# A mixture-of-experts stage: plain fp32 products in place of three products of split halves

## The chip, the cores and the metric

The kernel runs as one program on one core of a Trainium2 chip. The metric is the device time of one execution in microseconds (us); the time before is the median of three runs.

## The reference

Two attention layers, then two mixer layers on 256 tokens of width 1024, all in float32. The first mixer layer is followed by a dense feed-forward stage, the second by the expert stage that the change touches:

```python
def swiglu(x, w_gate, w_up, w_down):
    return (jax.nn.silu(x @ w_gate) * (x @ w_up)) @ w_down

def moe_swiglu(x, router_w, w_gate, w_up, w_down):
    logits = (x @ router_w).astype(jnp.float32)
    top_v, top_i = lax.top_k(logits, TOP_K)          # 2 of 8 experts
    gates = jax.nn.softmax(top_v, axis=-1)
    combine = jnp.sum(jax.nn.one_hot(top_i, N_EXPERTS) * gates[..., None], axis=-2)
    y = jnp.zeros_like(x)
    for e in range(N_EXPERTS):
        y = y + combine[..., e:e + 1] * swiglu(x, w_gate[e], w_up[e], w_down[e])
    return y
```

Each expert has two weight matrices of 1024 x 3584 and one of 3584 x 1024. A residual sum and a layer norm end the kernel.

## The kernel before, in words

All stages ahead of the experts (attention, mixers, dense feed-forward) are untouched by the change. Their products are partly plain fp32 (lines 700, 987, 1032, 1183: operands in plain fp32 tiles) and partly of split halves (the dense stage).

The expert stage works through items. An item is one expert with up to 128 of its tokens; an expert with more than 128 tokens gets a second item, and here there are eight items (112 issues each of gate, up and down pieces, 14 each per item). `items` holds the number of items and the expert of each; every engine reads it into a register and runs a `Fori` loop.

Per item:

- PE gathers the item's tokens, transposed, out of `x` with a 0/1 matrix `pick` (`gather`, line 1225: 16 plain fp32 products of 128 columns, into banks 4 and 5). DVE writes them as a high half `xe_hi` and a remainder `xe_lo`, both fp32r (`evacuate`, lines 2243 and 2245).
- The weights come in pieces of 1 MB, 128 partitions x 2048 numbers: 28 gate and up pieces (`NPIECE_UP`), then 14 down pieces, 42 in all (`NPIECE`). SP loads a piece (`load_piece`, line 666) as soon as PE is through with the piece seven ahead of it (`MOE_RING` = 7, semaphore `piece_used`).
- Each piece is split: ACT copies it to fp32r (`piece_hi`, the copy of line 1334), then POOL (even pieces, line 1698) or DVE (odd pieces, line 2258) subtracts that copy from the raw piece (`piece_lo`).
- PE takes seven parts `q` of 512 hidden columns (`NQ` = 7). For each it makes a gate and an up result: 8 steps of k, and in each three fp32r products of 128x128 by 512 columns: high x high (line 1289), high x low (1290), low x high (1291). ACT makes the silu (line 1600), DVE multiplies it by the up result (line 2266), PE transposes the hidden part (`turn_hidden`, line 1267), ACT and DVE write `he_hi` and `he_lo` (line 2271).
- After all seven parts come the 14 down pieces, two steps of k in each, again three fp32r products per output half (line 1304), all into banks 6 and 7.
- ACT copies banks 6 and 7 to `ye`; PE gathers the next item's tokens, then sends `ye` back to its tokens (the scatter, line 1315: 4 plain fp32 products of 512 columns, weighted by `pickT`), and transposes the next weights (`turn_picks`, line 1232); DVE adds the four results to `total` (line 2279).

So one item has 168 triples of products: 112 for gate and up (7 parts x 2 sides x 8 steps), 56 for down (28 steps x 2 halves). The order of work is written out by hand, one program per engine, tied by semaphores. After the last item come the statistics and the norm of `total` (lines 1735 to 1744), and the store (line 684).

## Time and profile before

| | |
|---|---|
| median of 3 runs | 2534.45 us (2527.3 to 2594.1) |
| profiled execution | 2534.83 us |
| its span, first to last instruction | 2533.0 us |
| mean granted TensorE clock | 0.927 of full speed |
| PE busy | 2230.7 us (88%) |
| POOL busy | 1416.7 us (56%) |
| DVE busy | 1696.7 us (67%) |
| ACT busy | 984.1 us (39%) |
| read from HBM | 499.96 MB, 198 GB/s over the span |

PE is TensorE's product, PEld its weight load (which may overlap), DVE VectorE, ACT ScalarE, POOL GpSimd, SP the engine that issues the DMAs. A row of products shows how many records stand in it. A plain fp32 product leaves two records, an fp32r product one: the 16 products of `gather` are 32 records and the 4 of the scatter are 8. Records of successive products overlap in the profile, since each lasts to its modelled end; the distance from one start to the next is what a product takes of PE's time. The clock is given as a share of full speed, 1.00 for 2.4 GHz and 0.50 for 1.2 GHz.

### The profile page before, as it was taken

How to read it: one execution, taken by the hardware profiler on the slowest of the kernel's cores; microseconds unless marked ns; L12 is line 12 of the kernel's file. 1: busy time of each engine (PE TensorE's matmuls, PEld its weight loads, DVE VectorE, ACT ScalarE, POOL GpSimd, SP SyncE). 2: the span in 40 equal slices, each digit the busy share in tenths (PEclk: the TensorE clock that was granted, in tenths of full speed). 3: DMA queues.
4: the chain of work that ended last, by engine and by line, in shares of the span. 5: the costliest groups of instructions: out<-in, count | busy, mean ns of one | idle time of the engine just before them, and what ended most of it. 6: DMA issues, size and time to landing. Idle time of an engine off the chain costs nothing.

```text
span 2533.0 us, 27077 instructions
## 1 busy us (share of the span) xinstructions
PE 2230.7 (88%) x10330; PEld 1724.9 (68%) x10330; DVE 1696.7 (67%) x1566; ACT 984.1 (39%) x1067; POOL 1416.7 (56%) x402
## 2 busy tenths in 40 slices
PE   4999989999968799986878989898888989889896
PEld 3785656765758499875856767676677767777675
DVE  3234622435395323049538989999898999999898
ACT  0112411112122233211226646565664646566463
POOL 0001400000262278625208979899897989989795
PEclk9886889959988899988889999999999999999999
DMA  8251423511440255443006879798787979878793
GB/s 300 82 202 67 148 91 113 185 39 62 153 133 1 67 172 178 150 153 133 1 34 222 315 268 324 280 316 318 277 318 270 322 264 332 315 279 317 277 320 132
DMA packets 238542, 502.07 MB, mean 198 GB/s; under 512 B 11242, under 2 KB 52866, under 8 KB 238338
## 3 DMA queue, kind: packets, MB, share of 16 engines
q1 hardware_dynamic: 238466, 501.03, 56.4%
q8 instruction: 51, 0.84, 0.1%
q14 instruction: 25, 0.20, 0.0%
HBM read 499.96 MB, written 1.05 MB: 198 GB/s over the span
## 4 chain that ended last, share of the span: by engine, by line
PE 37%; POOL 29%; issue 20%; DVE 10%; ACT 1%; DMA 0%; POOLq 0%; SPq 0%; DVEq 0%; ACTq 0%
POOL ring_r L1698 26%; PE bank L700 6%; PE bank L888 5%; DVE cacc L2025 4%; PE bank L1007 3%; POOL ring_r L1686 3%; PE bank L1032 2%; PE bank L1183 2%; PE bank L707 2%; PE bank L839 2%; PE bank L987 2%; DVE qkv L2044 2%; PE bank L1213 1%; PE bank L954 1%; PE bank L1199 1%
## 5 line engine op out<-in xcount | busy, mean ns | idle before, releaser
L1698 POOL TENSOR_TENSOR ring_r<-ring,more_his 128x2048 fp32r<-128x2048 f32 x96 | 629.2, 6572 | 33.6 <-ACT more_his L1334 33.6
L2258 DVE TENSOR_TENSOR ring_r<-ring,more_his 128x2048 fp32r<-128x2048 f32 x96 | 564.1, 5882 | 3.9 <-ACT more_his L1334 3.9
L1698 POOL TENSOR_TENSOR ring_r<-ring,ring_r 128x2048 fp32r<-128x2048 f32 x72 | 445.5, 6202 | 137.2 <-ACT ring_r L1334 137.2
L2258 DVE TENSOR_TENSOR ring_r<-ring,ring_r 128x2048 fp32r<-128x2048 f32 x72 | 431.6, 5995 | 13.7 <-ACT ring_r L1334 13.5
L1334 ACT ACTIVATE more_his<-ring 128x2048 fp32r<-128x2048 f32 x192 | 358.9, 1908 | 27.9 <-DMA ring<-in_moe_w_down_dram 27.9
L1290 PE MATMUL bank<-ring_r,xe_hi 128*128 128x512 f32 x896 | 354.3, 395 | 0.0
L1334 ACT ACTIVATE ring_r<-ring 128x2048 fp32r<-128x2048 f32 x144 | 268.0, 1908 | 3.8 <-DVE items L2225 3.8
L1289 PE MATMUL bank<-more_his,xe_hi 128*128 128x512 f32 x512 | 205.0, 400 | 30.5 <-POOL ring_r L1698 28.8
L1686 POOL TENSOR_TENSOR ring_r<-ring,ff_hi 128x2048 fp32r<-128x2048 f32 (+1 forms) x34 | 156.9, 4639 | 93.3 <-ACT ff_hi L1334 93.3
L1289 PE MATMUL bank<-ring_r,xe_hi 128*128 128x512 f32 x384 | 159.8, 416 | 49.1 <-DVE ring_r L2258 27.6
L1304 PE MATMUL bank<-ring_r,he_hi 128*128 128x512 f32 x640 | 184.9, 394 | 17.5 <-POOL ring_r L1698 17.5
L1291 PE MATMUL bank<-more_his,xe_lo 128*128 128x512 f32 x512 | 199.7, 390 | 0.0
L1290 PEld LDWEIGHTS bank<-ring_r,xe_hi 128*128 128x128 f32 x896 | 171.2, 191 | 33.1
L700 PE MATMUL bank<-uT,ring 128*128 128x256 f32 (+3 forms) x640 | 153.4, 403 | 2.8 <-ACT uT L1352 2.8
L1291 PE MATMUL bank<-ring_r,xe_lo 128*128 128x512 f32 x384 | 154.0, 401 | 0.0
L1304 PEld LDWEIGHTS bank<-ring_r,he_hi 128*128 128x128 f32 x640 | 118.3, 188 | 50.3 <-POOL ring_r L1698 26.2
L1032 PE MATMUL bank<-uT,ring 128*128 128x256 f32 x640 | 146.7, 394 | 2.0 <-ACT uT L1334 2.0
L700 PEld LDWEIGHTS bank<-uT,ring 128*128 128x128 f32 (+3 forms) x640 | 121.6, 192 | 34.9 <-issue 9.1
L1032 PEld LDWEIGHTS bank<-uT,ring 128*128 128x128 f32 x640 | 126.8, 199 | 21.2 <-issue 2.7
L1289 PEld LDWEIGHTS bank<-more_his,xe_hi 128*128 128x128 f32 x512 | 96.0, 188 | 65.9 <-POOL ring_r L1698 44.6
L1289 PEld LDWEIGHTS bank<-ring_r,xe_hi 128*128 128x128 f32 x384 | 74.7, 195 | 78.0 <-DVE ring_r L2258 31.0
L1715 DVE TENSOR_TENSOR pT<-bank,const 128x512 f32<-128x512 f32 (+3 forms) x16 | 8.3, 519 | 173.8 <-PE bank L727 173.8
(409 smaller groups left out, 3853.3 us busy)
## 6 DMA issues: line engine op xcount, KB each, us to landing
ring<-in_moe_w_gate_dram SPq DMA_DIRECT2D x112, 1024.0 KB, 5.1
ring<-in_moe_w_up_dram SPq DMA_DIRECT2D x112, 1024.0 KB, 5.1
ring<-in_moe_w_down_dram SPq DMA_DIRECT2D x112, 1024.0 KB, 4.9
ring<-in_w_in_dram SPq DMA_DIRECT2D x16, 2048.0 KB, 8.2
ring<-in_w_ada_dram SPq DMA_DIRECT2D x12, 2048.0 KB, 8.1
ring<-in_w_out_dram SPq DMA_DIRECT2D x8, 2048.0 KB, 7.8
ring<-in_w_in_dram SPq DMA_DIRECT2D x10, 1536.0 KB, 6.7
ring<-in_ffn_w_gate_dram SPq DMA_DIRECT2D x11, 1024.0 KB, 5.3
```

The lines of the kernel that those rows point to most:

```text
L700: last = mm(b[0:n, to:to + T], w[:, k, a:a + n], uT[:, k, :], start=(k == 0), stop=(k == KD - 1))
L888: ins = mm(o, w, m, start=first[0], stop=False, skip_group_check=True)
L1032: last = mm(b[:, f * T:(f + 1) * T], w[:, k, a:a + P], uT[:, k, :], start=(k == 0), stop=(k == KD - 1))
L1289: mm(b[:, :], xe_hi[:, k, :], hi[:, kk, :], start=(k == 0), stop=False)
L1290: mm(b[:, :], xe_hi[:, k, :], lo[:, kk, :], start=False, stop=False)
L1291: last = mm(b[:, :], xe_lo[:, k, :], hi[:, kk, :], start=False, stop=(k == KD - 1))
L1304: last = mm(bank[6 + c][:, :], a[:, k, :], w[:, kk, 512 * c:512 * c + 512], start=(k == 0 and a is he_hi and w is hi), stop=(k == KE - 1 a ...
L1334: return go(out, in_, ACT.Copy, scale=scale)
L1686: nc.gpsimd.tensor_tensor(lo[:, part, :], w[:, part, :], hi[:, part, :].bitcast(fp32), ALU.subtract)\
L1698: nc.gpsimd.tensor_tensor(piece_lo(p), piece_raw(p), piece_hi(p).bitcast(fp32), ALU.subtract).then_inc(S("lo_even"), 1)
L2025: ins = stt(cacc[:, f, :], src, w, cacc[:, f, :], ALU.mult, ALU.add)
L2258: tt(piece_lo(p), piece_raw(p), piece_hi(p).bitcast(fp32), ALU.subtract).then_inc(S("lo_odd"), 1)
```

## The change

The experts' weights are no longer split. PE multiplies plain fp32 `xe` and `he` by the raw pieces, one product where there were three. ACT's piece copies and the subtractions of POOL and DVE go, and with them the `fp32r` tiles; POOL has nothing left to do in this stage. The room is used for 14 raw pieces in place of 7 (`RAWS`).

The pieces come in a new order, as one stream over all items: a chunk of six pieces has two gate, two up and two down pieces, the down pieces of the part before. The first chunk (j = -2) has no down pieces. The work of one item thus runs into that of the next: chunk j = 5 of an item turns the last hidden part, gathers the next item's tokens, does the last down pieces, and then the next item's first gate and up pieces; chunk 6 holds the scatter. Two chunks stand ahead of the loop, the loop has seven chunks per pass and `more` = items - 1 passes, and five chunks and the last down pieces stand behind it. ACT now writes `xe` and `he` (two copies per gather, one per part); DVE keeps the product with the silu, the picks and the sums. The bank of the turned picks changes from 6 to 5, and the two banks of the turned hidden part become one.

```diff
 PIECE = SLOT // 2
-NPIECE_UP = 4 * NQ
-NPIECE = NPIECE_UP + D_FE // 256
-MOE_RING = 7
+NPIECE = 6 * NQ
+RAWS = 14
+HEAD, BODY_FROM = 10, RAWS
 FAR = 1e4
+
+
+def chunk_at(j):
+
+    return {-2: 0, -1: 4}.get(j, HEAD + 6 * j)
+
+
+def piece_of(s):
+
+    if s < 4:
+        return "gu"[s // 2], 0, 0, s % 2
+    j, r = (s - 4) // 6 - 1, (s - 4) % 6
+    if j % NQ == 5:
+        r = (r + 4) % 6
+    q = j + 2
+    if r < 4:
+        return "gu"[r // 2], q // NQ, q % NQ, r % 2
+    return "d", (q - 1) // NQ, (q - 1) % NQ, r % 2
...
+        more_raw = sb("more_raw", [P, RAWS - 2 * RING, PIECE])
+        xe, he = sb("xe", [P, KD, P]), sb("he", [P, 4, P])
+        hse = uT[:, 0:4, :].rearrange("p k t -> p (k t)").rearrange("p (a f) -> p a f", a=2)
+        ht = uT[:, 4:6, :].rearrange("p k t -> p (k t)")
...
+        def piece_raw(s):
+
+            j = s % RAWS
             if j < 2 * RING:
-                flat = memory[:, (first_ring + j // 2) % RING, j % 2 * PIECE:(j % 2 + 1) * PIECE]
+                flat = ring[:, (first_ring + j // 2) % RING, j % 2 * PIECE:(j % 2 + 1) * PIECE]
             else:
-                flat = more_his[:, j - 2 * RING, :]
-            return flat.rearrange("p (k n) -> p k n", n=FE_PART if p < NPIECE_UP else D)
...
+                flat = more_raw[:, j - 2 * RING, :]
+            return flat.rearrange("p (k n) -> p k n", n=D if piece_of(s)[0] == "d" else FE_PART)
...
+            for s in range(RAWS):
+                if s < 2 * RING:
+                    slot_free(sp, loads[len(loads) - RING + s // 2][0])
+                elif s == 2 * RING:
                     norm_rows(sp, NORMS - 1, A["ln_ffn_g_2"][1], A["ln_ffn_b_2"][1])
+                load_piece(s, bass.ds(0, 1))
             sp.wait_ge(S("items_ready"), 1)
-            nitems = sp.value_load(items[0:1, 4 * NE:4 * NE + 1], min_val=NE, max_val=2 * NE - 1)
-            with sp.Fori(1, nitems) as n:
-                e = sp.value_load(items[0:1, bass.ds(n + 2 * NE, 1)], min_val=0, max_val=NE - 1)
-                for p in range(NPIECE):
-                    sp.wait_ge(S("piece_used"), n * NPIECE + (p - MOE_RING + 1))
-                    load_piece(p, bass.ds(e, 1))
+            more = sp.value_load(items[0:1, 4 * NE:4 * NE + 1], min_val=NE - 1, max_val=2 * NE - 2)
+
+            with sp.Fori(0, more) as n:
+                e = [sp.value_load(items[0:1, bass.ds(n + (2 * NE + after), 1)], min_val=0, max_val=NE - 1) for after in range(2)]
+                for s in range(RAWS, RAWS + NPIECE):
+                    sp.wait_ge(S("piece_used"), n * NPIECE + (s - RAWS + 1))
+                    load_piece(s, bass.ds(e[piece_of(s)[1]], 1))
+            e = sp.value_load(items[0:1, bass.ds(more + 2 * NE, 1)], min_val=0, max_val=NE - 1)
+            for s in range(RAWS, HEAD + 32):
+                sp.wait_ge(S("piece_used"), more * NPIECE + (s - RAWS + 1))
+                load_piece(s, bass.ds(e, 1))
...
-            def gather():
+            def gather(half):
+
+                for f in range(4):
+                    for i in range(NT):
+                        last = mm(bank[5 - half][:, f * P:(f + 1) * P], x[:, i, (4 * half + f) * P:(4 * half + f + 1) * P],
+                                  pick[:, i, :], start=(i == 0), stop=(i == NT - 1))
+                last.then_inc(S("gathered"), 1)
+
+            def turn_picks():
+
+                for i in range(NT):
+                    last = nc.tensor.transpose(bank[5][:, i * P:(i + 1) * P], pickc[:, i, :], C("ident"))
+                last.then_inc(S("picks_full"), 1)
+
+            def turn_hidden(g):
+
+                pe.wait_ge(S("hidden"), g + 1)
+                for f in range(4):
+                    last = nc.tensor.transpose(bank[4][:, f * P:(f + 1) * P], ht[:, f * P:(f + 1) * P], C("ident"))
+                last.then_inc(S("hidden_turned"), 1)
+
+            def scatter(n, at, b):
+
+                mm(bank[b][:, :], pickT[:, at // 2, :], ye[:, 512 * (at % 2):512 * (at % 2) + 512], start=True, stop=True)\
+                    .then_inc(S("scattered"), 1)
+
+            def piece_here(n, s):
+
+                pe.wait_ge(piece_loaded[s % RAWS], n * (16 * NPIECE // RAWS) + 16 * (s // RAWS + 1))
+                return piece_raw(s)
+
+            def up_pieces(n, s0, b):
...
-                    for f in range(4):
-                        for i in range(NT):
-                            last = mm(bank[4 + half][:, f * P:(f + 1) * P], x[:, i, (4 * half + f) * P:(4 * half + f + 1) * P],
-                                      pick[:, i, :], start=(i == 0), stop=(i == NT - 1))
-                    last.then_inc(S("gathered"), 1)
-
-            def turn_picks():
-
-                for i in range(NT):
-                    last = nc.tensor.transpose(bank[6][:, i * P:(i + 1) * P], pickc[:, i, :], C("ident"))
-                last.then_inc(S("picks_full"), 1)
+                    w = piece_here(n, s0 + half)
+                    for kk in range(4):
+                        k = 4 * half + kk
+                        last = mm(bank[b][:, :], xe[:, k, :], w[:, kk, :], start=(k == 0), stop=(k == KD - 1))
+                    last.then_inc(S("piece_used"), 1)
+
+            def down_pieces(n, g, s0):
+
+                pe.wait_ge(S("he_ready"), g + 1)
+                for half in range(2):
+                    q = piece_of(s0 + half)[2]
+                    w = piece_here(n, s0 + half)
+                    for kk in range(2):
+                        k = 2 * half + kk
+                        for c in range(2):
+                            last = mm(bank[6 + c][:, :], he[:, k, :], w[:, kk, 512 * c:512 * c + 512],
+                                      start=(q == 0 and k == 0), stop=(q == NQ - 1 and k == 3))
+                    last.then_inc(S("piece_used"), 1)
+
+            def chunk(n, j):
+
+                s0, q, g = chunk_at(j), (j + 2) % NQ, n * NQ + (j + 2)
+                b = 2 * (q % 2)
+                if j == 0:
+                    pe.wait_ge(S("acc_added"), n * 4 + 4)
+                if j == 5:
+                    turn_hidden(g - 1)
+                    pe.wait_ge(S("picks_copied"), n + 1)
+                    pe.wait_ge(S("picked"), n + 2)
+                    gather(0)
+                    pe.wait_ge(S("he_ready"), g)
+                    gather(1)
+                    down_pieces(n, g - 1, s0)
+                    s0 += 2
+                if q == 0:
+                    pe.wait_ge(S("xe_ready"), n * 2 + (4 if j == 5 else 2))
+                up_pieces(n, s0, b)
+                if j > -2 and j != 5:
+                    turn_hidden(g - 1)
+                if j == 0:
+                    turn_picks()
+                if j == 6:
+                    pe.wait_ge(S("ye_copied"), n + 1)
+                    for at, to in enumerate((5, 0, 1)):
+                        scatter(n, at, to)
+                up_pieces(n, s0 + 2, b + 1)
+                if j == 6:
+                    pe.wait_ge(S("acc_added"), n * 4 + 5)
+                    scatter(n, 3, 5)
+                if j > -2 and j != 5:
+                    down_pieces(n, g - 1, s0 + 4)
 
             def experts():
...
+                more = pe.value_load(items[0:1, 4 * NE:4 * NE + 1], min_val=NE - 1, max_val=2 * NE - 2)
+                chunk(0, -2)
+                chunk(0, -1)
+                with pe.Fori(0, more) as n:
+                    for j in range(NQ):
+                        chunk(n, j)
+                n = more
+                for j in range(5):
+                    chunk(n, j)
+                turn_hidden(n * NQ + 6)
+                down_pieces(n, n * NQ + 6, chunk_at(5))
+                pe.wait_ge(S("ye_copied"), n + 1)
+                for at in range(4):
+                    scatter(n, at, at)
...
+                def gathered_copy(m):
+
+                    for half in range(2):
+                        act.wait_ge(S("gathered"), m * 2 + (half + 1))
+                        copy(xe[:, 4 * half:4 * half + 4, :], bank[5 - half][:, :].rearrange("p (f s) -> p f s", f=4))\
+                            .then_inc(S("xe_ready"), 1)
+
+                def hidden_copy(g):
+
+                    act.wait_ge(S("hidden_turned"), g + 1)
+                    copy(he[:, :, :], bank[4][:, :].rearrange("p (f s) -> p f s", f=4)).then_inc(S("he_ready"), 1)
+
+                def gate_silu(n, j):
+
+                    q = (j + 2) % NQ
+                    act.wait_ge(S("piece_used"), n * NPIECE + (chunk_at(j) + (4 if j == 5 else 2)))
+                    go(hse[:, q % 2, :], bank[2 * (q % 2)][:, :], ACT.Silu).then_inc(S("gate_silu"), 1)
+
+                def copy_out(n):
+
+                    act.wait_ge(S("piece_used"), n * NPIECE + (chunk_at(5) + 2))
                     copy(ye[:, 0:512], bank[6][:, :])
                     copy(ye[:, 512:D], bank[7][:, :]).then_inc(S("ye_copied"), 1)
+
+                def chunk(n, j):
+
+                    g = n * NQ + (j + 2)
+                    if j == 5:
+                        hidden_copy(g - 1)
+                        gathered_copy(n + 1)
+                        copy_out(n)
+                    gate_silu(n, j)
+                    if j > -2 and j != 5:
+                        hidden_copy(g - 1)
+                    if j == 0:
+                        act.wait_ge(S("picks_full"), n + 1)
+                        copy(pickT[:, :, :], bank[5][:, 0:NT * P].rearrange("p (i s) -> p i s", i=NT)).then_inc(S("picks_copied"), 1)
+
+                gathered_copy(0)
+                chunk(0, -2)
+                chunk(0, -1)
+                with act.Fori(0, more) as n:
+                    for j in range(NQ):
+                        chunk(n, j)
+                n = more
+                for j in range(5):
+                    chunk(n, j)
+                hidden_copy(n * NQ + 6)
+                act.wait_ge(S("piece_used"), n * NPIECE + NPIECE)
+                copy(ye[:, 0:512], bank[6][:, :])
+                copy(ye[:, 512:D], bank[7][:, :]).then_inc(S("ye_copied"), 1)
                 norm_scale(NORMS - 1)
 
...
-            nitems = pool.value_load(items[0:1, 4 * NE:4 * NE + 1], min_val=NE, max_val=2 * NE - 1)
-            with pool.Fori(0, nitems) as n:
-                for p in range(0, NPIECE, 2):
-                    pool.wait_ge(S("hi_ready"), n * NPIECE + (p + 1))
...
+                def gated(n, g, j):
+
+                    q = (j + 2) % NQ
+                    dve.wait_ge(S("gate_silu"), g + 1)
+                    dve.wait_ge(S("piece_used"), n * NPIECE + (chunk_at(j) + (6 if j == 5 else 4)))
+                    tt(ht[:, :], bank[2 * (q % 2) + 1][:, :], hse[:, q % 2, :], ALU.mult).then_inc(S("hidden"), 1)
+
+                def add_out(n, at, b):
+
+                    part = total[:, at // 2, 512 * (at % 2):512 * (at % 2) + 512]
+                    dve.wait_ge(S("scattered"), n * 4 + (at + 1))
+                    dve.wait_ge(S("acc_added"), n * 4 + (at + 1))
+                    tt(part, part, bank[b][:, :], ALU.add).then_inc(S("acc_added"), 1)
+
+                def chunk(n, j, last_item=False):
+
+                    g = n * NQ + (j + 2)
+                    if j > -2:
+                        gated(n, g - 1, j - 1)
+                    if j == 1 and not last_item:
+                        dve.wait_ge(S("picks_full"), n + 1)
+                        pick_tokens(n + 1)
+                    if j == 6:
+                        for at, b in enumerate((5, 0, 1)):
+                            add_out(n, at, b)
+                        add_out(n, 3, 5)
 
```

## Rows read from the trace of the kernel before

**Rows 1.** The page: busy time by engine, and the chain that ended last.

```profile
...
PE 2230.7 (88%) x10330; PEld 1724.9 (68%) x10330; DVE 1696.7 (67%) x1566; ACT 984.1 (39%) x1067; POOL 1416.7 (56%) x402
...
PE 37%; POOL 29%; issue 20%; DVE 10%; ACT 1%; DMA 0%; POOLq 0%; SPq 0%; DVEq 0%; ACTq 0%
POOL ring_r L1698 26%; PE bank L700 6%; PE bank L888 5%; DVE cacc L2025 4%; PE bank L1007 3%; POOL ring_r L1686 3%; PE bank L1032 2%; PE bank L1183 2%; PE bank L707 2%; PE bank L839 2%; PE bank L987 2%; DVE qkv L2044 2%; PE bank L1213 1%; PE bank L954 1%; PE bank L1199 1%
...
```

**Rows 2.** Busy time in stretches; two of the eight items.

```profile
...
core 0: us, PE busy (x) PEld busy (x) DVE busy (x) ACT busy (x) POOL busy (x), PEclk, DMA share, GB/s
...
1492.00:1638.00 146.00, 131.29 (x571) 102.76 (x570) 135.82 (x48) 84.64 (x60) 131.74 (x22) 0.98 0.85 302
1638.00:1784.00 146.00, 131.41 (x574) 102.97 (x574) 137.09 (x47) 85.44 (x58) 133.01 (x21) 0.99 0.85 302
...
```

**Rows 3.** Groups of instructions in the expert loop, shapes apart.

```profile
...
L1698 POOL TENSOR_TENSOR ring_r<-ring,more_his 128x2048 fp32r<-128x2048 f32 x96 | 629.2, 6572 | 33.6 <-ACT more_his L1334 33.6
L2258 DVE TENSOR_TENSOR ring_r<-ring,more_his 128x2048 fp32r<-128x2048 f32 x96 | 564.1, 5882 | 3.9 <-ACT more_his L1334 3.9
...
L1334 ACT ACTIVATE more_his<-ring 128x2048 fp32r<-128x2048 f32 x192 | 358.9, 1908 | 27.9 <-DMA ring<-in_moe_w_down_dram 27.9
...
L1267 PE MATMUL bank<-const,uT 128*128 128x128 f32 x224 | 33.5, 272 | 0.0
...
```

**Rows 4.** Timeline of PE between two items: start, length, engine, line, [idle before].

```profile
...
1482.81 3.73 PE L1225 MATMUL bank<-pick,x 128*128 128x128 f32 x32
1486.38 3.60 PE L1315 MATMUL bank<-ye,pickT 128*128 128x512 f32 x8
1489.82 0.38 PE L1232 MATMUL bank<-const,pickc 128*128 128x128 f32 x2
1490.59 0.50 PE L1289 MATMUL bank<-ring_r,xe_hi 128*128 128x512 f32 x1 [0.39 <-POOL ring_r L1698]
1490.93 0.40 PE L1290 MATMUL bank<-ring_r,xe_hi 128*128 128x512 f32 x1
...
1493.21 0.39 PE L1291 MATMUL bank<-ring_r,xe_lo 128*128 128x512 f32 x1
1497.29 0.80 PE L1289 MATMUL bank<-ring_r,xe_hi 128*128 128x512 f32 x1 [3.69 <-DVE ring_r L2258]
...
```

**Rows 5.** Timeline of PE, plain fp32 products of line 1183.

```profile
...
1290.65 22.91 PE L1183 MATMUL bank<-ring,uT 128*128 128x512 f32 x53
```

**Rows 6.** The same of line 987.

```profile
...
324.83 15.61 PE L987 MATMUL bank<-ring,uT 128*128 128x512 f32 x36
```

**Rows 7.** Timeline of PE, one turn of the hidden part.

```profile
...
2451.16 0.60 PE L1267 MATMUL bank<-const,uT 128*128 128x128 f32 x4
```

**Rows 8.** Timeline of PE, a stretch of products of 8 columns.

```profile
...
1121.69 5.00 PE L1048 MATMUL bank<-wba,uT 128*128 128x8 f32 x32
...
```

**Rows 9.** Single microseconds: granted clock and DMA rate.

```profile
...
1485.00:1486.00 1.00, 1.00 (x11) 1.00 (x11) 0.97 (x2) 1.00 (x2) 0.03 (x1) 1.00 1.00 369
...
1125.00:1126.00 1.00, 1.00 (x6) 1.00 (x6) 0.00 (x0) 0.00 (x0) 0.90 (x2) 0.50 1.01 395
1129.00:1130.00 1.00, 1.00 (x4) 0.82 (x3) 1.00 (x3) 0.20 (x1) 0.92 (x2) 0.50 0.00 0
...
```

**Rows 10.** Timeline of all engines, the end.

```profile
...
2510.64 3.73 PE L1225 MATMUL bank<-pick,x 128*128 128x128 f32 x32
2510.84 1.09 ACT L1334 ACTIVATE ye<-bank 128x512 f32<-128x512 f32 x2 [15.59 <-PE bank L1304]
...
2514.22 3.60 PE L1315 MATMUL bank<-ye,pickT 128*128 128x512 f32 x8
...
2527.64 0.40 SPq L684 DMA_DIRECT2D out_dram<-x  x1
```

**Rows 11.** Timeline of all engines, start of the expert loop.

```profile
...
1338.23 5.78 PE L1225 MATMUL bank<-pick,x 128*128 128x128 f32 x32 [4.51 <-DVE pickc L2233]
...
1345.70 0.49 PE L1289 MATMUL bank<-ring_r,xe_hi 128*128 128x512 f32 x1 [1.47 <-DVE xe_lo L2245]
...
```

165 lines of the change are left out of this document (27 added, 138 removed).

## The prediction

> **What bounds the kernel now.** I read the page first [rows 1]: PE is busy 88% of the span, yet the chain that ended last runs for 26% of it through one POOL line, 1698, the subtraction that makes the low halves. An engine at 88% is thus not what sets the pace of the expert stage. Next the stretches, one item each [rows 2]: in 146 us POOL is busy 132 us, DVE 136, PE 131, ACT 85, and the DMA share is 0.85. Then the groups by shape [rows 3]: a low half costs POOL 6.57 us and DVE 5.88 us, and each has 21 of the 42 pieces of an item. For POOL that is 138 us, plus the stop at the end of an item. PE's product groups show the other side: at line 1304 PE sat idle before its products until POOL delivered.
>
> How much PE idles is worked out from distances between starts, since the length of a record (390 ns) overlaps the next. In [rows 4] the fp32r products from 1490.93 to 1493.21 are 11 records, so 10 distances: 0.228 us each. The loop's 4032 of them take 919 us. The hidden turns are 4 records in 0.60 us, each 0.27 long, so 0.11 apart and 0.44 per turn [rows 7]; 56 turns make 24.6. From the starts in [rows 4] a gather is 3.57 us and a scatter 3.44, seven each between the first and the last item: 25.0 and 24.1. Seven turned picks at 0.22 make 1.5. Together 994 us of work. The loop lasts from 1345.70 to 2510.64 [rows 10, 11], 1164.9 us. So PE idles about 171 us there, 21 per item. That idle time is all that the removal of the splits can give; if PE gets more new work than that, the kernel gets slower.
>
> **The products.** Per item 504 fp32r products go and 168 plain fp32 products of 512 columns come. Their price stands in the same trace, with an activation tile as the stationary side and raw weights streaming, as in the new code. Line 1183: 53 records in 22.91 us, the last 0.59 long, so 22.32 over 52 distances, 0.4292 per record [rows 5]. Line 987: 36 records in 15.61 us, 15.02 over 35, 0.4291 [rows 6]. The scatter, in the expert loop itself, has 8 records in 3.60: 3.01 over 7, 0.430 [rows 4]. Two records make a product, so it costs 0.858 us; the three fp32r products that it replaces cost 0.684. All 1344 products take 1153.4 us where 4032 took 919: PE gets 234 us of new work. For the bounds I take 0.853 and 0.863, half a per cent either way (-7 and +7 us).
>
> **What stays beside them on PE.** Turns 24.6, seven gathers 25.0, seven scatters 24.1. Picks are now turned eight times: 1.8. At each loop end PE stood still for 0.39 us before the next item's first product [rows 4]; that row names POOL, so it is at most the branch, and I keep 0.4 for each of seven passes: 2.8.
>
> **What is taken away.** ACT's copies (1.91 us each), the subtractions on POOL and DVE [rows 3], the writes of `xe_lo` and `he_lo`: none is on PE, and their whole worth is the idle time above. ACT keeps per chunk one silu and one copy, DVE one product: some 2 us of work in a chunk of 20.
>
> **Waits that the new order adds or moves.** PE waits in front of each turn for silu and product of the part before. Between the last up product of that part and its turn stand four down steps (8 products, 6.9 us) and the first side of the next part (another 6.9). The product on DVE is one instruction behind the last up piece, so it is hidden. The copy to `he` has the second side, 6.9 us, as cover. In chunk 5 the turn stands after the down pieces alone, still 6.9 us; the copies of the gathered tokens lie under the last down pieces, and the copy of banks 6 and 7 under the next gate products. Behind each of these waits everything on PE is queued, so if the cover failed in all 56 parts, some 2.3 us each (product, turn, copy and hand-overs) would cost 129 us. Once it does fail: after the very last up piece nothing is left to do but that chain. I take 2.5 us, between 1.5 and 4.
>
> **Loads.** SP issues the same 336 pieces, each now waiting for the piece fourteen ahead. Nothing else is queued there until the store. An item is 44.0 MB; at 154 us that asks for 286 GB/s, while the loop draws 302 now [rows 2], and single microseconds show 369 to 395 [rows 9]. Even at 302 an item's loads take 146 us, so PE is late, not DMA: 0 us.
>
> **Start and end.** The first product waits no longer for two DVE writes per half but for one ACT copy, 0.6 us after the gather that ends at 1344.0: start at 1344.9 in place of 1345.70 [rows 11], -0.8. Seven pieces lay there by then already. Of the seven added ones the last four stand on SP behind the norm's rows, and so behind the end of the mixer; PE reads them first in the third chunk, ten pieces or 34 us after its start. DVE's four scalings into `total` now stand behind its first product with a silu; PE asks for them in the third chunk too. Nothing is late by this. At the end the gather of a ninth item, 3.6 us from 2510.64, falls away. ACT's copies to `ye` end at 2511.93, so the scatter starts some 2.1 us earlier than at 2514.22 [rows 10]; from there to the store nothing changes: -2.1.
>
> **Sum.** New loop: 1153.4 + 24.6 + 25.0 + 24.1 + 1.8 + 2.8 + 2.5 = 1234.2 us against 1164.9, +69.3. With -0.8 and -2.1 the kernel is 66.4 us longer. The profiled execution took 2534.83 us (span 2533.0, 1.8 around it), practically the median of 2534.45. That gives 2601 us, 2.6% slower. 2% of this kernel is 51 us, about what a measurement can tell from no change. The forecast's own range, from the bounds of the products, the last chain and the loop ends, is 2592 to 2612.
>
> **The clock.** The items run at a granted clock of 0.98 to 0.99 [rows 2], the rest of the loss coming after idle stretches such as the 3.69 us at 1497.29 [rows 4]. Those vanish, so I take full speed. One row speaks against it: after 5 us of products of 8 columns [rows 8] the clock stood at 0.50, with PE busy all through the microseconds at 1125 and 1129 [rows 9]. The gather with its 128 columns did not do that: 1.00 at 1485 [rows 9].
> The Trainium skill says in TensorE: Matmul & The Clock Gate, section Part 1, that activity releases the throttle and that it returns when PE idles. By that rule a PE without gaps loses nothing at the gather, and 2601 stands; the microsecond at 1125 was without gaps and yet at 1.2 GHz, and a case like it is the first rival.
>
> **Rivals.**
> *Half clock around the gather.* Turn, gather and turned picks are narrow products in a row, now without a scatter behind them. If they did as the 8 columns, the wide products behind would run at half speed for some 7 us (the two microseconds at 0.50 lie four apart, with a little on either side), losing 3.5 per pass: 7 x 3.5 = 24 us, 2626. For it: rows 8 and 9; against it: the microsecond at 1485.
>
> *A price per piece.* The first product behind a wait takes 0.34 us to the next start in place of 0.228 [rows 4]. If the new stream paid those 0.11 us at each of 336 pieces, that were 37 us: 2638. Against it: that product had truly waited for a signal, and the stretch of line 1183 has its 53 records at one distance although three results end in it and each begins with a wait [rows 5].
>
> *Fewer passes: the other side.* The new product could cost less than 0.858. If the two records of a product shared a pass, so that it took three fourths of the time (0.644 us), the stage would be 1344 x 0.214 = 288 us shorter: 2313. It decides from 0.809 us per product on (66.4 / 1344 below mine), there the kernel breaks even. For it: where two products in a row use the same stationary tile, as in the down pieces, something could be saved. Against it: the scatter has just such pairs, and its distance is the same 0.430 [rows 4].
> The Trainium skill gives, in FP8 and Floating Point Precision, section TensorE Precision Notes, "True FP32: 4 passes through PE array". An estimate from it, four times 512 columns at 2.4 GHz, is 0.853 us, which would make the products 1147 us and leaves this rival no room.
>
> *A sum too long.* The 81 us beside the products would have to shrink by 16 for the result to come within 2%. That could be if the turns or the loop ends hid under other work: 2580.
>
> **Chances.** Forecast 0.71; half clock 0.08; a price per piece 0.10; a sum too long 0.08; fewer passes 0.03. So faster 0.03, within 2% 0.08, slower 0.89. The range leaves out the two cases below it and most of what lies above the price per piece: 2588 to 2636.
>
> **What would show it.** In the profile after, POOL has no row in the expert stage and ACT and DVE are busy below 15% of it; an item lasts 154 to 155 us; PE is busy through every stretch at a clock of 1.00, and its products there are x2688 records at a distance of 0.429; the DMA rate is near 286 GB/s. PE waits before a turn or a down piece would show a cover that failed, PE waiting for a load would show DMA as the bound. A distance well below 0.429, or an item under 149 us, would make the prediction wrong.

## The result, and the profile after

| | before | after |
|---|---|---|
| median of 10 runs | 2528.79 us | 2607.59 us |
| ratio to before, 95% interval | | 1.026 (1.022 to 1.030) |
| profiled execution | 2534.83 us | 2595.86 us |
| its span | 2533.0 us | 2593.6 us |

The kernel is 2.6% slower; the forecast was 2601 us, 2.6% slower. The median after is no good measure: five of the ten runs lie between 2587.9 and 2590.3 us at a mean granted clock of 0.935, three between 2653.3 and 2655.7 at 0.909, two between, and the ratio leaves the longest out (the last section shows where such a difference arises). The profiled executions are 61.0 us apart, where the forecast had 66.4.

The page of the kernel after, against [rows 1]: busy time by engine, and the chain that ended last.

```profile
span 2593.6 us, 23079 instructions
...
PE 2411.6 (93%) x8952; PEld 1473.2 (57%) x8952; DVE 658.3 (25%) x1302; ACT 378.9 (15%) x747; POOL 346.3 (13%) x234
...
PE 84%; DVE 10%; POOL 3%; ACT 1%; issue 1%; DMA 0%; SPq 0%; DVEq 0%; ACTq 0%; POOLq 0%
PE bank L1266 30%; PE bank L1278 15%; PE bank L709 6%; PE bank L897 5%; DVE cacc L2086 4%; PE bank L1016 3%; POOL ring_r L1753 3%; PE bank L1041 2%; PE bank L1192 2%; PE bank L848 2%; PE bank L996 2%; PE bank L716 2%; DVE qkv L2105 2%; PE bank L1222 1%; PE bank L963 1%; PE bank L1233 1%
...
```

POOL's busy time fell from 1416.7 to 346.3 us and DVE's from 1696.7 to 658.3, and none of that shows in the time. The chain now runs through PE for 84% of the span; its first line is 1266, the gate and up products, the next 1278, the down products. POOL's line for the low halves of the experts is gone from it.

The stretches of two items after, against [rows 2]. They are 154.5 us long in place of 146.

```profile
...
core 0: us, PE busy (x) PEld busy (x) DVE busy (x) ACT busy (x) POOL busy (x), PEclk, DMA share, GB/s
...
1485.00:1639.50 154.50, 154.50 (x408) 71.89 (x407) 8.50 (x15) 10.26 (x19) 0.00 (x0) 1.00 0.85 285
1639.50:1794.00 154.50, 154.50 (x409) 71.89 (x407) 8.50 (x15) 10.26 (x19) 0.00 (x0) 1.00 0.85 285
...
```

PE is busy in all 154.5 us, at a granted clock of 1.00. DVE has 8.5 us of work and ACT 10.3. The DMA rate is 285 GB/s where it was 302.

One passage from item to item on PE after, against [rows 4], from the gather in chunk 5 to the end of chunk 6.

```profile
...
1485.00 3.74 PE L1233 MATMUL bank<-pick,x 128*128 128x128 f32 x32
1488.58 7.03 PE L1278 MATMUL bank<-more_raw,he 128*128 128x512 f32 x16
1495.44 20.76 PE L1266 MATMUL bank<-ring,xe 128*128 128x512 f32 x48
1516.04 0.60 PE L1247 MATMUL bank<-const,uT 128*128 128x128 f32 x4
1516.48 2.74 PE L1252 MATMUL bank<-ye,pickT 128*128 128x512 f32 x6
1519.06 7.03 PE L1266 MATMUL bank<-ring,xe 128*128 128x512 f32 x16
1525.92 1.02 PE L1252 MATMUL bank<-ye,pickT 128*128 128x512 f32 x2
1526.78 7.03 PE L1278 MATMUL bank<-ring,he 128*128 128x512 f32 x16
1533.65 7.03 PE L1266 MATMUL bank<-more_raw,xe 128*128 128x512 f32 x16
...
```

No row has an idle time in brackets, so PE waited for nothing. From 1526.78 to 1533.65, eight products in 16 records, are 6.87 us: 0.429 per record, as in [rows 5, 6]. The loop's pass ends at 1533.65 and the next begins with no gap. Three of the scatter's four products stand between gate and up products, the fourth behind the up products.

Groups by shape after, in the expert loop, against [rows 3]; behind the second bar the idle time ahead of them.

```profile
...
L1266 PE MATMUL bank<-ring,xe 128*128 128x512 f32 x1405 | 614.8, 592 | 0.0
...
L1278 PE MATMUL bank<-more_raw,he 128*128 128x512 f32 x384 | 168.8, 592 | 0.7 <-ACT he L1370 0.7
...
L2303 DVE TENSOR_TENSOR uT<-bank,uT 128x512 f32<-128x512 f32 x56 | 38.7, 691 | 1051.3 <-PE bank L1266 1051.3
...
L1641 ACT ACTIVATE uT<-bank 128x512 f32<-128x512 f32 x56 | 33.4, 597 | 974.5 <-PE bank L1266 974.5
...
```

PE waited 0.7 us before its products, once in 1230 us. DVE and ACT waited for PE: 1051 and 975 us.

The end after, against [rows 10].

```profile
...
2566.06 0.60 PE L1247 MATMUL bank<-const,uT 128*128 128x128 f32 x4
...
2567.34 7.13 PE L1278 MATMUL bank<-more_raw,he 128*128 128x512 f32 x16 [0.69 <-ACT he L1370]
...
2575.65 3.70 PE L1252 MATMUL bank<-ye,pickT 128*128 128x512 f32 x8 [1.17 <-ACT ye L1370]
...
2589.18 0.40 SPq L693 DMA_DIRECT2D out_dram<-x  x1
```

The one exposed chain shows here: after the last turn at 2566.06 the next products begin at 2567.34.

### The profile page after: what moved, and what is told of

It is laid out like the page before. It is cut to its first block, busy times and chain, and to the rows that moved or that the text cites. A ratio compares the mean times of both kernels' runs of the same rounds, so it can differ in the third digit from the quotient of the medians.

```text
span 2593.6 us, 23079 instructions
## 1 busy us (share of the span) xinstructions
PE 2411.6 (93%) x8952; PEld 1473.2 (57%) x8952; DVE 658.3 (25%) x1302; ACT 378.9 (15%) x747; POOL 346.3 (13%) x234
## 4 chain that ended last, share of the span: by engine, by line
PE 84%; DVE 10%; POOL 3%; ACT 1%; issue 1%; DMA 0%; SPq 0%; DVEq 0%; ACTq 0%; POOLq 0%
PE bank L1266 30%; PE bank L1278 15%; PE bank L709 6%; PE bank L897 5%; DVE cacc L2086 4%; PE bank L1016 3%; POOL ring_r L1753 3%; PE bank L1041 2%; PE bank L1192 2%; PE bank L848 2%; PE bank L996 2%; PE bank L716 2%; DVE qkv L2105 2%; PE bank L1222 1%; PE bank L963 1%; PE bank L1233 1%
## 5 line engine op out<-in xcount | busy, mean ns | idle before, releaser
L1266 PE MATMUL bank<-ring,xe 128*128 128x512 f32 x1408 | 616.2, 592 | 0.7 <-ACT xe L1370 0.7
L1266 PEld LDWEIGHTS bank<-ring,xe 128*128 128x128 f32 x1408 | 265.5, 190 | 325.2 <-issue 324.3
L1278 PE MATMUL bank<-ring,he 128*128 128x512 f32 x512 | 224.9, 592 | 0.0
L1278 PE MATMUL bank<-more_raw,he 128*128 128x512 f32 x384 | 168.8, 592 | 0.7 <-ACT he L1370 0.7
L1266 PE MATMUL bank<-more_raw,xe 128*128 128x512 f32 x384 | 168.7, 592 | 0.0
L1278 PEld LDWEIGHTS bank<-ring,he 128*128 128x128 f32 x512 | 97.3, 190 | 122.5 <-issue 122.5
L1208 PE MATMUL bank<-uT_r,ff_hi 128*128 128x256 f32 x352 | 101.4, 288 | 9.7 <-POOL ring_r L1753 9.7
L1209 PE MATMUL bank<-u_lo,ff_hi 128*128 128x256 f32 x352 | 100.7, 286 | 0.0
L1210 PE MATMUL bank<-uT_r,ring_r 128*128 128x256 f32 x352 | 100.7, 286 | 0.0
L2086 DVE SCALAR_TENSOR_TENSOR cacc<-hpad,cvec,cacc 128x256 f32<-128x256 f32 x180 | 97.0, 592 | 1.9
```

Source lines behind the costliest of these rows:

```text
L1208: mm(o, hi[:, k, a], u_hi[:, k, :], start=(k == 0), stop=False)
L1209: mm(o, hi[:, k, a], u_lo[:, k, :], start=False, stop=False)
L1210: last = mm(o, lo[:, k, a], u_hi[:, k, :], start=False, stop=(k == KD - 1))
L1266: last = mm(bank[b][:, :], xe[:, k, :], w[:, kk, :], start=(k == 0), stop=(k == KD - 1))
L1278: last = mm(bank[6 + c][:, :], he[:, k, :], w[:, kk, 512 * c:512 * c + 512], start=(q == 0 and k == 0), stop=(q == NQ - 1 and k == 3))
L2086: ins = stt(cacc[:, f, :], src, w, cacc[:, f, :], ALU.mult, ALU.add)
```

## The experiments

### The old order with plain fp32

The change has two parts. Here the order, the slots and the hidden part are as before, and only the products are plain.

```diff
-                                    mm(b[:, :], xe_hi[:, k, :], hi[:, kk, :], start=(k == 0), stop=False)
-                                    mm(b[:, :], xe_hi[:, k, :], lo[:, kk, :], start=False, stop=False)
-                                    last = mm(b[:, :], xe_lo[:, k, :], hi[:, kk, :], start=False, stop=(k == KD - 1))
+                                    last = mm(b[:, :], xe[:, k, :], w[:, kk, :], start=(k == 0), stop=(k == KD - 1))
...
-                        copy(piece_hi(p), piece_raw(p)).then_inc(S("hi_ready"), 1)
...
-                    nc.gpsimd.tensor_tensor(piece_lo(p), piece_raw(p), piece_hi(p).bitcast(fp32), ALU.subtract).then_inc(S("lo_even"), 1)
```

> The order and the seven slots of the kernel before, with one plain fp32 product per step and no splits. Theory (PE's work alone sets the time): an item has the same products, turns, gather and scatter as after, 154.5 us, plus some 0.4 us at each item's end, so the profiled span is 2590 to 2603 us and the ratio to before 1.02 to 1.03. Rival (the flat stream or the 14 slots hide something large that plain fp32 alone would expose): an item of 157 us or more, a span over 2615 us.

Measured: ratio 1.047 (1.041 to 1.053), span 2659.5 us. The time is a miss by 56 us, the item is not. Timeline of PE in this kernel, around the first passage between items and at the next gather:

```profile
...
1555.62 3.73 PE L1221 MATMUL bank<-pick,x 128*128 128x128 f32 x32
1559.19 3.60 PE L1308 MATMUL bank<-ye,pickT 128*128 128x512 f32 x8
1562.62 0.38 PE L1228 MATMUL bank<-const,pickc 128*128 128x128 f32 x2
1562.84 27.63 PE L1285 MATMUL bank<-ring,xe 128*128 128x512 f32 x64
...
1710.12 3.73 PE L1221 MATMUL bank<-pick,x 128*128 128x128 f32 x32
...
```

From gather to gather are 154.50 us, to the hundredth what the kernel after has (1485.00 to 1639.50). What is too much lies ahead of the expert loop: its first gather starts at 1401.5 us, in the kernel after at 1337.8, 64 us earlier (the spans differ by 66). I ran the same kernel again.

> The same kernel as e1_old_order_fp32. There the expert loop had the item of 154.5 us as foreseen, but began at 1408 us in place of 1344, after longer stretches at the 1.2 GHz clock in the attention layers, whose code is the same. If that clock pattern is chance, some of these runs come out at 2590 to 2603 us; if this kernel brings it about, all stay above 2625 us. The item is 154.5 us either way.

Measured: ratio 1.023 (1.017 to 1.028), median 2598.5 us, three of five runs between 2596.4 and 2598.5 at a clock of 0.933; the profiled one took 2660.8 at 0.907, as in the first run of this kernel. In it the item is again 154.50 us (gathers at 1709.61 and 1864.11). So the 64 us go with the clock ahead of the loop, not with this kernel. Of the flat stream with its 14 slots, the other part of the change, the ratios show nothing (1.023 against 1.026, with intervals that overlap); the runs at the higher clock are 2596.4 to 2598.5 us at 0.933 there and 2587.9 to 2590.3 at 0.935 after, some 8.5 apart. That difference is no measure either: the kernel before, timed beside each, was itself slower beside the former (2533.0 to 2538.3 us for its five shortest runs, against 2526.0 to 2528.6 for its five shortest beside the kernel after). The old order's ninth gather is a real part of it, but a small one: its scatter begins 3.6 us after the last down product's end (2637.13 to 2640.70), in the kernel after 1.4. In the item it is worth nothing, since the old order left PE no gap either once nothing had to be split.

### Loads halved

```diff
+                if s >= RAWS:
+                    k = to.shape[1] // 2
+                    to, src = to[:, 0:k, :], src[:, 0:k, :]
                 sp.dma_start(to, src).then_inc(piece_loaded[s % RAWS], 16)
```

> The kernel after, but from the 15th piece on each load brings only the first half of its rows (the other half keeps old weights). Theory (loads are late nowhere and cost the products nothing): an item stays at 154.5 us while the DMA rate falls to about 143 GB/s; the span stays within 5 us of 2594. Rival (loads slow PE's reads, or PE waits for pieces in between): the distance between records falls below 0.427 us and the span by more than 10 us.

Measured: ratio 1.025 (1.022 to 1.029). One item of this kernel:

```profile
...
1640.00:1794.50 154.50, 154.50 (x408) 71.89 (x407) 8.49 (x15) 10.26 (x19) 0.00 (x0) 1.00 0.49 143
...
```

Half the DMA rate, the same item. (The span of 2586.5 us is 7 below that of after, 2 more than expected; the first gather starts 6.5 us earlier, so the stages ahead made it.) Loads neither delay nor slow PE.

### Seven pieces ahead

```diff
-                    sp.wait_ge(S("piece_used"), n * NPIECE + (s - RAWS + 1))
+                    sp.wait_ge(S("piece_used"), n * NPIECE + (s - 6))
```

> The kernel after, but SP keeps only seven pieces ahead in place of fourteen. Theory: at 286 GB/s seven pieces are 24 us of PE's work, a load lands in about 5 us, so nothing changes: item 154.5 us, span within 5 us of 2594. Rival (the depth of 14 is what keeps PE without gaps): PE waits for loads, the item is over 157 us.

Measured: ratio 1.027 (1.020 to 1.033), span 2591.0 us. One item:

```profile
...
1640.00:1794.50 154.50, 154.50 (x409) 71.89 (x408) 8.50 (x15) 10.26 (x19) 0.00 (x0) 1.00 0.85 285
...
```

As expected; the fourteen slots are not needed.

### Splits at no cost

The kernel before without its subtractions; PE waits for ACT's copy and uses it on both places.

```diff
-                    pe.wait_ge(S("lo_odd" if p % 2 else "lo_even"), n * (NPIECE // 2) + (p // 2 + 1))
-                    return piece_hi(p), piece_lo(p)
+                    pe.wait_ge(S("hi_ready"), n * NPIECE + (p + 1))
+                    return piece_hi(p), piece_hi(p)
```

> The kernel before, but with no subtractions on POOL and DVE: each step has its three fp32r products, all with the high copy (the low part of the weights is left out). Theory (three fp32r products are cheaper for PE than one plain fp32 product, and before it was the subtractions that held them up): an item takes 504 x 0.228 + 10.3 = 125 us of PE, if loads keep up at 352 GB/s; time 2370 to 2420 us, at least 110 us below before and 170 below after. Rival (fp32r products on this stream are held up by something else, as the loads or the order at the item's end): an item stays above 140 us, time above 2480.

Measured: median 2396 us, the profiled run 2422.3 at a mean clock of 0.898, the fastest 2353.9. Two items:

```profile
...
1640.00:1765.00 125.00, 125.00 (x576) 102.73 (x575) 15.99 (x26) 85.86 (x59) 0.00 (x0) 1.00 0.96 353
1765.00:1890.00 125.00, 125.00 (x576) 102.70 (x576) 15.98 (x26) 85.74 (x59) 0.00 (x0) 1.00 0.96 353
...
```

From gather to gather an item is 124.9 us (the sum foreseen was 125), with PE busy throughout and loads at 353 GB/s. From the first gather to the ninth are 999.5 us, in the kernel before 1172.4: the subtractions had held PE up by 173 us, which is the idle time that the prediction had worked out as 171. The three fp32r products are the cheaper form for PE, and the making of the halves held them up. The kernel after removed both. (This kernel leaves out the low part of the weights, so it shows a time and is no replacement.)

### Some pieces whole, the rest split

If a plain product costs PE 0.174 us more than three of halves but POOL and DVE nothing, a few of them should balance the engines. Four kernels build on the kernel before; pieces in `WHOLE` are multiplied raw with a plain copy `xe` of the gathered tokens, and no engine splits them.

```diff
+                                if p in WHOLE:
+                                    pe.wait_ge(piece_loaded[p % MOE_RING], n * (16 * NPIECE // MOE_RING) + 16 * (p // MOE_RING + 1))
+                                    w = piece_raw(p)
+                                    for kk in range(4):
+                                        k = 4 * half + kk
+                                        last = mm(b[:, :], xe[:, k, :], w[:, kk, :], start=(k == 0), stop=(k == KD - 1))
+                                    last.then_inc(S("piece_used"), 1)
+                                    continue
...
+                        nc.vector.tensor_copy(xe[:, 4 * half:4 * half + 4, :], b)
```

> The kernel before, but 8 of the 28 gate and up pieces of an item (2, 5, 10, 13, 18, 21, 24, 27) are multiplied whole in plain fp32, the other 34 stay split. Theory (an fp32 product costs PE 0.858 us against 0.684 for three of halves, and before it was POOL's and DVE's subtractions that held PE up): PE has 125.1 + 8 x 0.70 = 130.7 us per item, POOL 17 x 6.65 = 113, so PE is the bound; what is left is the start of an item, where PE waited 0.4 and 3.7 us for its first split pieces. Item 131 to 137 us, ratio to before 0.953 to 0.972. Rival (plain fp32 slows the kernel wherever it is put): ratio 1.0 or more.

> Six whole pieces, four of them the first of the item (0, 1, 2, 3, 14, 27). PE 125.1 + 6 x 0.70 = 129.3 us, POOL 18 x 6.65 = 120 us, and POOL and DVE have the 13.7 us of the first four pieces for a start. Theory: item 129 to 134 us, ratio 0.948 to 0.964; as good as h8_even with fewer whole pieces, because the waits at the start of the item go. If these waits don't matter, h8_even and this differ by less than 0.3%.

> Eight whole pieces, four of them the first (0, 1, 2, 3, 10, 15, 20, 25). PE 130.7 us, POOL 113. Theory: item 130.7 to 132.5 us with next to no PE waits, ratio 0.950 to 0.958.

> Ten whole pieces, four of them the first (0, 1, 2, 3, 8, 13, 16, 19, 24, 27). PE 125.1 + 10 x 0.70 = 132.1 us, POOL 16 x 6.65 = 106. Theory: PE alone is the bound, item 132.1 to 133 us, 1.4 us per item or 0.4% slower than h8_first: each whole piece costs PE 0.70 us. Rival (POOL's splits are still the bound at ten): faster than h8_first.

Measured, the item as the distance from gather to gather:

| kernel | item foreseen | item | ratio to before |
|---|---|---|---|
| h8_even | 131 to 137 us | 135.1 us | 0.964 (0.958 to 0.970) |
| h6_first | 129 to 134 | 136.1 | 0.966 (0.959 to 0.973) |
| h8_first | 130.7 to 132.5 | 134.7 | 0.963 (0.954 to 0.971) |
| h10_first | 132.1 to 133 | 134.9 | 0.984 (0.975 to 0.994) |

Their ratios lie below 1, but three items are some 2 us over the upper end. (h10_first's ratio goes with the clock, not the item: its profiled run took 2441.4 us at a mean clock of 0.928, the three timed ones 2477 to 2505 at 0.902 to 0.912.) Whole pieces at the start are worth 0.5 us per item against the same number spread evenly, not the 4 I had put there. h10_first misses its expectation in another way too: it should have been 1.4 us per item behind h8_first and is 0.3 behind. Its two more whole pieces cost PE more work, but they also cut its waits for POOL in the window below from 20.0 to 14.5 us, 0.8 per item. So neither side of that expectation held: PE was not yet the only bound, and ten were not faster than eight. The waits view shows where the 2 us are. For each row: who waited for what, us in total, times, the longest; from 1416 to 2400 us, some seven items. First h6_first, then h8_first.

```profile
...
PE bank L1316 <- POOL ring_r L1711: 23.2, 28, 0.9
...
PE bank L1301 <- POOL ring_r L1711: 12.2, 23, 0.8
...
```

```profile
...
PE bank L1316 <- POOL ring_r L1711: 20.0, 28, 0.9
...
```

In h8_first 20.0 us in seven items are 2.9 per item. Line 1316 are the down products, all split in these kernels. POOL needs 6.65 us for each pair of pieces there and PE 5.5, so PE runs into it. My expectations had compared sums over the item, and POOL's sum was the smaller; but with seven slots it can only be seven pieces ahead, so each run of split pieces must balance by itself. The next kernel tests this: eight whole pieces again, two of them down pieces, with `he` from a plain copy by ACT.

```diff
-WHOLE = (0, 1, 2, 3, 10, 15, 20, 25)
+WHOLE = (0, 1, 2, 3, 14, 19, 33, 38)
...
+                            if q in DOWN:
+                                copy(he[:, d:d + 4, :], bank[4 + q % 2][:, :].rearrange("p (f s) -> p f s", f=4))
```

> The kernel before with eight whole pieces again, now two of them among the down pieces (0, 1, 2, 3, 14, 19, 33, 38), which ACT serves with a plain copy of that hidden part. In h8_first the only waits that PE had left were before split down pieces, all 14 of which POOL and DVE had to split in a row at 6.65 us per pair, against 5.5 us of PE work. Theory: PE has the same 130.7 us, and with two of the down pieces whole these waits shrink: item 131 to 133.5 us against 134.7, total 10 to 28 us below h8_first at the same clock in the stages ahead. Rival (POOL and DVE are late over the whole item, wherever the whole pieces stand): item 134.5 us or more.

Measured: ratio 0.960 (0.951 to 0.969), the lowest of the mixed kernels, with an interval that overlaps theirs; fastest run 2425.95 us against h8_first's 2434.04, 8 us less where 10 to 28 were expected (the items alone, 1.8 us each, make 15 in eight). The waits in the same window, and from the timeline the starts of two gathers:

```profile
...
PE bank L1332 <- POOL ring_r L1730: 9.1, 14, 0.9
...
```

```profile
...
2062.70 1.05 PE L1230 MATMUL bank<-pick,x 128*128 128x128 f32 x8
2195.51 3.73 PE L1230 MATMUL bank<-pick,x 128*128 128x128 f32 x32
...
```

The item is 132.8 us, within the expected 131 to 133.5, PE's waits 9.1 us in place of 20.0. So it matters where the whole pieces stand, and the rival (134.5 us or more) is out.

### The subtractions on DVE alone

The 6.65 us for a pair of pieces had a cause of their own. In the mixed kernels POOL and DVE often work apart, and there the same subtraction is short. Timeline of h8_first, POOL and then DVE:

```profile
...
1650.26 4.50 POOL L1711 TENSOR_TENSOR ring_r<-ring,more_his 128x2048 fp32r<-128x2048 f32 x1 [15.32 <-ACT more_his L1346]
1659.14 4.91 POOL L1711 TENSOR_TENSOR ring_r<-ring,more_his 128x2048 fp32r<-128x2048 f32 x1 [4.38 <-ACT more_his L1346]
...
1749.75 6.67 POOL L1711 TENSOR_TENSOR ring_r<-ring,ring_r 128x2048 fp32r<-128x2048 f32 x1
...
```

```profile
...
1657.30 2.29 DVE L2273 TENSOR_TENSOR ring_r<-ring,more_his 128x2048 fp32r<-128x2048 f32 x1 [7.23 <-ACT more_his L1346]
...
1752.46 6.10 DVE L2273 TENSOR_TENSOR ring_r<-ring,ring_r 128x2048 fp32r<-128x2048 f32 x1
...
```

POOL takes 4.50 us at 1650.26, while DVE is idle, and 6.67 at 1749.75, while DVE works. DVE takes 2.29 at 1657.30, nearly all of it before POOL begins at 1659.14, and 6.10 at 1752.46. The kernel before has a 2.29 too. Its timeline, DVE and then POOL:

```profile
...
1505.26 2.29 DVE L2258 TENSOR_TENSOR ring_r<-ring,more_his 128x2048 fp32r<-128x2048 f32 x1 [0.56 <-ACT more_his L1334]
...
```

```profile
...
1495.03 6.62 POOL L1698 TENSOR_TENSOR ring_r<-ring,more_his 128x2048 fp32r<-128x2048 f32 x1
1507.10 4.93 POOL L1698 TENSOR_TENSOR ring_r<-ring,more_his 128x2048 fp32r<-128x2048 f32 x1 [5.46 <-ACT more_his L1334]
...
```

POOL was idle from 1501.65 to 1507.10, and DVE's short row falls into just that time. These rows lay in the trace from the start. The lengths alone, 2.29 and 4.50, add up to 6.8; side by side the two took about 6.6, as long as one after the other. If that is so, DVE alone makes two halves in 4.6 us where the two engines together need 6.6. Two kernels: the kernel before with all low halves on DVE, in one of them but piece 0 of each item.

```diff
-                    for p in range(1, NPIECE, 2):
+                    for p in range(NPIECE):
+                        if p in POOLED:
+                            continue
...
-                for p in range(0, NPIECE, 2):
+                for p in POOLED:
```

> The kernel before with all low halves but piece 0 of each item made by DVE; POOL makes that one, while DVE is busy with the gathered tokens and the sums. Theory, that the two engines make each other slow: in the kernel before DVE's subtraction of 128x2048 took 2.29 us at 1505.26, while POOL was idle, and 6.08 us in the rows where POOL worked beside it; POOL took 4.5 us alone (h8_first, 1650.26) and 6.6 beside DVE. Then DVE makes 41 in 41 x 2.29 = 94 us per item, with 12.6 us of other work 107, under PE's 125.0: the item is 125 to 127 us, DVE's mean subtraction 2.3 to 2.6 us, the fastest run 2354 to 2375 us, the ratio 0.93 to 0.95. Rival, that DVE's 6.08 us come from ACT's copies, the loads or the tiles and not from POOL: 41 x 5.9 + 12.6 = 255 us per item, some 3400 us in all.

> As d1_dve_alone, with piece 0 on DVE too, behind its four sums at the end of an item, so that POOL does nothing in the expert stage. Theory: no subtraction is longer than 2.3 us but where DVE waits; PE waits some 2.4 us for piece 0 of each item (DVE is done with the sums at 1490.7 in the rows of the kernel before, PE asks at 1490.2), so the item is 127 to 129 us, the ratio 0.94 to 0.96. Rival as there: some 260 us per item.

Measured: d1_dve_alone 0.935 (0.930 to 0.939), median 2368.9 us, the fastest kernel here that computes the whole stage; d0_dve_all 0.948 (0.941 to 0.955), median 2403.3. Groups by shape of d1_dve_alone in the expert loop, then of d0_dve_all:

```profile
...
L2264 DVE TENSOR_TENSOR ring_r<-ring,more_his 128x2048 fp32r<-128x2048 f32 x184 | 415.0, 2286 | 9.5 <-ACT more_his L1338 9.5
...
L2264 DVE TENSOR_TENSOR ring_r<-ring,ring_r 128x2048 fp32r<-128x2048 f32 x132 | 297.9, 2286 | 19.4 <-ACT ring_r L1338 19.3
...
L1293 PE MATMUL bank<-ring_r,xe_hi 128*128 128x512 f32 x382 | 150.9, 395 | 2.7 <-POOL ring_r L1702 2.7
...
L1702 POOL TENSOR_TENSOR ring_r<-ring,ring_r 128x2048 fp32r<-128x2048 f32 x7 | 31.9, 4559 | 848.7 <-ACT ring_r L1338 848.7
...
```

```profile
...
L1293 PE MATMUL bank<-ring_r,xe_hi 128*128 128x512 f32 x366 | 148.8, 407 | 19.3 <-DVE ring_r L2257 19.3
...
```

The subtraction takes 2286 ns on DVE in all 316 rows, and POOL's seven, made beside DVE's narrow work, 4559. PE waits 2.7 us in seven items. Gathers two items apart start at 1462.07 and 1713.13 in d1_dve_alone, so the item is 125.5 us, nearly that of the kernel without subtractions (124.9), and the profiled span is 170 us shorter than before. In d0_dve_all they start at 1459.66 and 1718.71: 129.5 us per item, half a microsecond over the expected, and PE waits 2.8 us for piece 0 each time. The wait is 2.4 us longer than in d1_dve_alone, the item 4.0. The other 1.6 us are clock: after the wait that ends at 1728.86 the granted clock fell to 0.50 from 1730 to 1733, and the starts of products there are 0.43 us apart in place of 0.23. In one item (gathers at 2107.31 and 2235.26) the same wait was followed by a clock of 1.00, and it took 127.95 us. So a wait of 2.8 us can go with 4.4 us lost.

So the fp32r form was not too dear to feed; its halves were made by two engines that hold each other up.

## Why the prediction was right

*The number.* The mechanism held, but that forecast and ratio are both 2.6% is in part luck. The two profiled executions are 61.0 us apart, and the runs at the common level 60 (2588 against 2528), which is 2.4%; the 66.4 foreseen were some 5 too many, sized below. The ratio comes out at 1.026 because it counts two longer runs after, 2601.9 and 2624.9 us. The range had a slip too: the bounds named for it (7 either way for the products, 1 less or 1.5 more for the last chain, 2.8 less for the loop ends) give 2590 to 2610, not 2592 to 2612; the 2595.9 of the profiled execution lies in both.

*The products.* 0.858 us foreseen, 0.859 measured (6.87 us for eight). This term decides all: 1344 x 0.858 against 4032 x 0.228.

*The idle time that could be won.* 171 us foreseen. In the kernel after PE stands still for one gap of 0.7 us in the loop, so all of it was won, and it was less than the 234 us of new work. "Idle" was too simple a word: the waits of PE that the trace of before names in the loop add up to 120 us (135 waits for POOL, 10 for DVE). The other 51 are products further apart than 0.228 us, as those just behind a wait or at the lower clock; the distances had caught both.

*The loop.* 1234.2 us foreseen. The loop runs from 1344.27 to 2574.3 (2567.34 + 7.13, less the 0.16 by which a record outlasts its distance), 1230.0 us. Two small terms were sized too large: the loop ends cost nothing in place of 2.8 us, and the last chain costs 0.8 us beyond its turn (2566.06 to 2567.34 is 1.28, 0.44 of it the turn) in place of 2.5. The 0.39 us in [rows 4] were indeed POOL's, as the row said.

*Start and end.* The first product began at 1344.27 (foreseen 1344.9). From the last product to the end of the span are 19.3 us (foreseen 20.3). The missing microsecond lies in the store: from the issue of the store to the end of the span are 4.4 us (2589.18 to 2593.6), before 5.4 (2527.64 [rows 10] to 2533.0).

*Covers.* None failed: from the loop's first product to the last turn no row of PE has a wait. The only two are those at the end, shown above.

*Loads.* 285 GB/s, and neither half the bytes nor half the depth changes the item.

*The rivals.* Half clock around the gather: the clock was 1.00 in each item's stretch, gather included. What spoke for this rival was read loosely: the microsecond at 1125 is not after 5 us of products of 8 columns but within them, and the clock was at 1.00 up to 1123 and at 0.50 from 1124 to 1130. By the rule of the Trainium skill in TensorE: Matmul & The Clock Gate, section Part 1, activity releases the throttle, so a PE without gaps should keep it; the expert loop agrees, the last section has a stretch that doesn't. A price per piece: records keep their 0.429 across pieces. Fewer passes: the down products with their pairs on one stationary tile have the same distance. The sum too long: the loop came out 4.2 us below its sum, not 16.

What was shown and what only argued: that the split was the holdup before is shown by the kernel without it (item 124.9 us), and that the two engines slow each other by DVE alone (2.29 us for 5.88, item 125.5); that the order of the stream doesn't matter in the item, by the old order with plain products (154.50 us both); the price of a plain product by both. That a wait of PE is what brings the clock down in d0_dve_all is argued from the order of rows, not shown: one of seven equal waits had no such fall.

## What to carry to other kernels

Before taking work off an engine that is late, add up what the busiest other engine gets in return: here PE's idle time (171 us) was the whole prize and the new products cost 234. Read the price of a product from distances between starts, not from the length of its record. And before replacing a form because a helper engine is late, look for the shortest row of the late instruction and for what its neighbours did then: the 2.29 us at 1505.26 in the trace of before pointed to DVE alone, at 0.935 of the time, where the change made 1.026 and a mix of both forms 0.96.

## What the runs showed of the hardware

A subtraction of two 128x2048 tiles in SBUF takes DVE 2.29 us alone and 6.1 beside POOL's, POOL 4.5 alone and 6.6 beside DVE's (DVE's 2.29 in all 316 rows of d1_dve_alone; POOL's 4.50 in one row of h8_first, 4.56 in the seven of d1_dve_alone). Sharing the work between them was slower than DVE alone by 6.6 to 4.6 us per pair. The Trainium skill says in GPSIMD Engine Reference, section 1. Specifications, that the SBUF interfaces are shared with VectorE, with contention for DVE instructions with two SBUF inputs; the rows agree, and my prediction did not ask for it, since it took the durations of [rows 3] as given.

The clock of the attention layers falls out differently from run to run, with the same code. The stretch from 282 to 322 us in the kernel after, then in the first run of the old order with plain fp32:

```profile
...
282.00:322.00 40.00, 37.76 (x199) 26.70 (x199) 21.76 (x52) 14.99 (x45) 9.66 (x8) 0.91 0.49 163
...
```

```profile
...
282.00:322.00 40.00, 40.00 (x128) 28.37 (x128) 15.80 (x40) 13.17 (x43) 12.72 (x10) 0.50 0.25 83
...
```

PE's records fill 37.76 and 40.00 of 40 us, at 0.91 of full speed in one and 0.50 in the other, and it gets 199 against 128 of them done. The first kernel is further on in its code by then, so the counts are not of the same products. Where they part can be seen: from 240 to 268 us both timelines of PE have the same products, starting within 0.1 us of each other, at a clock of 0.50. Then, again the kernel after first:

```profile
...
270.00:275.00 5.00, 5.00 (x23) 2.91 (x22) 2.94 (x7) 2.02 (x6) 1.25 (x2) 0.98 0.65 225
...
```

```profile
...
270.00:275.00 5.00, 5.00 (x14) 2.91 (x14) 1.64 (x3) 0.53 (x3) 0.92 (x1) 0.50 0.72 239
...
```

The Trainium skill says in TensorE: Matmul & The Clock Gate, section Part 1, that activity releases the throttle; the second kernel, busy throughout by its records and at 1.2 GHz up to 322 us, does not agree with it. What decides between the two I don't know. Together with a like stretch in the second layer this makes the expert loop start some 64 us later (first gather at 1401.5 against 1337.8). The expert loop itself never shows it: its item is 154.50 us in all of these. A comparison of two such kernels by their totals needs either many runs or the distances inside the stage that was changed.
